# Writing the attention mask into the score banks with TensorE, in the second block of a fused two-block fp32 kernel

## The chip, the cores and the metric

One Trainium2 chip, one of its cores. The metric is the device time of one execution in microseconds. The kernel before was timed in three runs, and its median is what the change is measured against.

## The reference, cut to what matters

Two blocks run one after the other on 256 tokens of width 1024, all in fp32. The first block (convolution, neighbourhood attention, a dense and a mixture-of-experts feed-forward) isn't touched. The second block has two layers. Each layer has windowed attention over the tokens and a context of 256 tokens, beside a chunked mLSTM scan:

```python
s_win = jnp.einsum('bnqhgd,bnkhd->bhgnqk', qb, kw).astype(jnp.float32) * scale
valid = (jnp.abs(qpos - kpos) <= WINDOW) & (kpos >= 0) & (kpos < T)
s_win = jnp.where(valid, s_win, -jnp.inf)
s_ctx = jnp.einsum('bnqhgd,bchd->bhgnqc', qb, kc).astype(jnp.float32) * scale
p = jax.nn.softmax(jnp.concatenate([s_win, s_ctx, s_sink], axis=-1), axis=-1)
```

There are 8 query heads of width 64, a window of 128 tokens to either side, and a learned sink score per head. In the first layer (not in the second, which is the last) the context's own tokens are queries too; they attend to the 256 context keys alone, without a mask.

## The kernel before, in words

Each engine has its own program, written out in order, and the engines are held together by semaphores. PSUM is used as eight banks of 128 x 512 fp32. On TensorE, `fill(key, bank, read_by)` (L382 on) waits until the former content of a bank has been read, by the semaphore and value that the former user named in `read_by`; the other engines wait with `tile(...)` until a bank is full. Products are issued through the helper `mm` (its line in the profile is L403); a product in fp32 is two matmul instructions in the trace.

**The pairs.** The attention of the second block goes by pairs, (layer, i, qt): heads i and i + 4 together, and one tile of 128 queries. The first layer has 16 pairs (i = 0 to 3, qt = 0 to 3), the second has 8 (qt = 0 and 1). Pairs with qt below 2 are queries of x: they have 512 keys and a mask. Pairs with qt of 2 or 3 are context queries: 256 keys and no mask. In the text a pair is counted from 0 within its layer, so pair n of the first layer has a mask if n mod 4 is 0 or 1.

**The rounds.** A pair is worked on over several rounds (20 in the first layer, 12 in the second). In round n:
- TensorE (from L882) transposes the probabilities of pair n - 2 (L895, banks 5 and 6, 8 or 4 transposes), writes the scores of pair n into banks 3 and 4 (two products with 64 rows each, one per head), and multiplies the turned probabilities of pair n - 3 with the values (bank 2 or 7). Then it issues the round's share of the projections for the mLSTM part: of 48 shares in the first layer and 40 in the second. A share is two products of 512 columns or four of 256, and eight products fill one chunk, in bank 0 or 1.
- VectorE (from L2084) first takes pair n - 1: sum of the exponentials (L2093), reciprocal (L2094), and scaling of the probabilities in place (L2098). Then pair n: it adds the mask to both banks of scores and writes the result to SBUF (L2111), takes the maximum of it (L2114), or straight from PSUM where there is no mask (L2116), and combines it with the sink (L2119). Up to two pieces of the mLSTM convolution (L1906, L1909) follow.
- ScalarE (from L1384) first copies the projection chunks that TensorE finishes in round n (`copies_until`, L1354 and L1361), each of which waits for its chunk. Then it copies the transposed pair n - 2 out of PSUM (L1395), and computes for each of the two heads of pair n the sink's exponential (L1406) and the scores' (L1408), with the row sum read out behind it. An exponential table is loaded ahead of the first of a layer.

Engines work through their own programs strictly in this order. Banks 3 and 4 of a masked pair are given back by `att_scored`, which L2111 raises; those of a pair without a mask by `att_exp`, which the two exponentials raise. The masked scores lie in `prob2_flat` (two pairs in turn), where the exponentials, the scaling and the transposes work on them in place. Ahead of writing there, VectorE waits for the transposes of pair n - 2.

The weights come over SP's queue into a ring of slots, each 1 MB unit waiting until its slot is free. `con` holds constants, among them the identity `ident` and `win_mask` (2 x 512 columns, 0 or -1e30).

Of the kernel before, what the change touches and what calls it, by code (L numbers as in the profile page):

```python
# [8 lines left out]
ALU = mybir.AluOpType  # L9
ACT = mybir.ActivationFunctionType  # L10
AX = mybir.AxisListType


P = 128
T = 256
TT = T // P
# [8 lines left out]
DH = 64  # L25
# [134 lines left out]
def build(nc, weights, params, consts, x_t, ctx_t, p_t, rel, out):  # L160
    with ExitStack() as ctx:
# [63 lines left out]
        def slot_view(slot):  # L225
# [67 lines left out]
            qk_weighted qk_turned keys_turned keys_weighted inter_scaled state_out mh_num mh_out  # L293
            mz_copied mo_copied
            mh_sumsq mh_std mh_normed mh_mixed
            att_scored att_max att_exp att_prob att_turned att_out x_added
            pad_zeroed dve_order""".split()
        s = {n: ctx.enter_context(nc.semaphore(n)) for n in names}
        weights_in = [ctx.enter_context(nc.semaphore(f"weights_in{i}")) for i in range(MOE_SLOTS)]
# [76 lines left out]
        def _(eng):  # L376
# [505 lines left out]
            def block2_attention(l):  # L882
                items = att_pairs(l)
                eng.wait_ge(s["rope_out"], 5 * (l + 1))
                eng.wait_ge(s["vg_out"], 4 * (l + 1))
                for n in range(att_rounds(l)):
                    if 2 <= n < len(items) + 2:
                        item = items[n - 2]
                        k = ATT[item]
                        eng.wait_ge(s["att_prob"], k)  # L890
                        for half in range(2):
                            o = fill(("at",) + item + (half,), 5 + half, (s["att_turned"], 2 * k - 1 + half))
                            for kt in range(4 if item[2] < TT else 2):
                                at = (2 * (k % 2) + half) * 2 * T + kt * P
                                last = eng.transpose(o[:, kt * P:kt * P + P], prob2_flat[:, at:at + P], ident)  # L895
                            last.then_inc(bank_full[5 + half], 1)
                    if n < len(items):
                        _, i, qt = items[n]
                        k = ATT[items[n]]
                        keys = slice(0, 2 * T) if qt < TT else slice(T, 2 * T)  # L900
                        cols = slice(0, 2 * T) if qt < TT else slice(0, T)
                        read_by = (s["att_scored"], k) if qt < TT else (s["att_exp"], 2 * k)
                        for half in range(2):
                            p0 = DH * half
                            o = fill(("as",) + items[n] + (half,), 3 + half, read_by)
                            mm(o[:, cols], aq[p0:p0 + DH, i, qt * P:qt * P + P], ak[p0:p0 + DH, keys], True, True)\
                                .then_inc(bank_full[3 + half], 1)
                    if 3 <= n < len(items) + 3:
                        _, i, qt = items[n - 3]
                        k = ATT[items[n - 3]]  # L910
                        eng.wait_ge(s["att_turned"], 2 * k)
                        b = 2 if i % 2 else 7
                        if qt == 0:
                            o2 = fill(("ao", l, i), b, (s["att_out"], CC * l + i + 1))
                        kts = 4 if qt < TT else 2
                        for kt in range(kts):
                            vt = kt if qt < TT else TT + kt
                            for half in range(2):
                                at = (2 * (k % 2) + half) * 2 * T + kt * P
                                last = mm(o2[DH * half:DH * half + DH, qt * P:qt * P + P],  # L920
                                          vtok[:, vt, DH * half:DH * half + DH], pt2_flat[:, at:at + P],
                                          kt == 0, kt == kts - 1)
                        if qt == (3 if l == 0 else 1):
                            last.then_inc(bank_full[b], 1)
                    yield
# [250 lines left out]
        def _(eng):  # L1176
# [207 lines left out]
            def block2_attention(l):  # L1384
                items = att_pairs(l)
                for n in range(att_rounds(l)):
                    yield
                    if 2 <= n < len(items) + 2:
                        item = items[n - 2]
                        k = ATT[item]  # L1390
                        w = 2 * T if item[2] < TT else T
                        for half in range(2):
                            o = tile(eng, "at", *item, half)
                            at = (2 * (k % 2) + half) * 2 * T
                            eng.activation(pt2_flat[:, at:at + w], o[:, 0:w], ACT.Copy).then_inc(s["att_turned"], 1)  # L1395
                    if n < len(items):
                        _, i, qt = items[n]
                        k = ATT[items[n]]
                        w = 2 * T if qt < TT else T
                        eng.wait_ge(s["att_max"], k)  # L1400
                        for half in range(2):
                            bias = rmax[:, k % 4, half:half + 1]
                            at = (2 * (k % 2) + half) * 2 * T
                            pr = prob2_flat[:, at:at + w]
                            src = pr if qt < TT else tile(eng, "as", *items[n], half)[:, 0:w]
                            eng.activation(esink[:, k % 4, half:half + 1], par[:, PC(f"sink{l}", i + CC * half)],  # L1406
                                           ACT.Exp, bias=bias)
                            eng.activation(pr, src, ACT.Exp, bias=bias, accum_out=rsum[:, k % 4, half:half + 1])\  # L1408
                                .then_inc(s["att_exp"], 1)
# [125 lines left out]
        def _(eng):  # L1535
# [547 lines left out]
            def block2_attention(l):  # L2083
# [4 lines left out]
                for n in range(att_rounds(l)):  # L2088
                    if 1 <= n < len(items) + 1:
                        k = ATT[items[n - 1]]  # L2090
                        w = 2 * T if items[n - 1][2] < TT else T
                        eng.wait_ge(s["att_exp"], 2 * k)
                        link(eng.tensor_tensor(rsum[:, k % 4, :], rsum[:, k % 4, :], esink[:, k % 4, :], ALU.add))  # L2093
                        link(eng.reciprocal(rinv[:, k % 4, :], rsum[:, k % 4, :]))  # L2094
                        for half in range(2):
                            at = (2 * (k % 2) + half) * 2 * T
                            pr = prob2_flat[:, at:at + w]
                            ins = eng.tensor_scalar(pr, pr, rinv[:, k % 4, half:half + 1], None, ALU.mult)  # L2098
                        ins.then_inc(s["att_prob"], 1)
                    if n < len(items):  # L2100
                        _, i, qt = items[n]
                        k = ATT[items[n]]
                        for half in range(2):
                            tile(eng, "as", *items[n], half)
                            if n >= 2:
                                tile(eng, "at", *items[n - 2], half)
                        sinks = nsink[:, l, :].rearrange("p (a b) -> p b a", a=2)[:, i, :]
                        if qt < TT:
                            at = 2 * (k % 2) * 2 * T
                            pr = prob2_flat[:, at:at + 4 * T].rearrange("p (a b) -> p a b", b=2 * T)  # L2110
                            eng.tensor_tensor(pr, ps[:, 3:5, :], rows(con[:, CN("win_mask", qt * 2 * T, 2 * T)], 2),  # L2111
                                              ALU.add).then_inc(s["att_scored"], 1)
                            eng.wait_ge(s["att_scored"], k)
                            link(eng.tensor_reduce(rmax[:, k % 4, :], pr, AX.X, ALU.max, negate=True))  # L2114
                        else:
                            eng.tensor_reduce(rmax[:, k % 4, :], ps[:, 3:5, 0:T], AX.X, ALU.max, negate=True)\  # L2116
                                .then_inc(s["att_scored"], 1)
                            eng.wait_ge(s["att_scored"], k)
                        eng.tensor_tensor(rmax[:, k % 4, :], rmax[:, k % 4, :], sinks, ALU.min)\  # L2119
                            .then_inc(s["att_max"], 1)  # L2120
                    if n >= 4 and items[n - 4][2] == last_qt:
                        i = items[n - 4][1]
                        o = tile(eng, "ao", l, i)
                        eng.tensor_tensor(mix2[i][:, 0:w_out], o[:, 0:w_out], azs[:, i, 0:w_out], ALU.mult)\
                            .then_inc(s["att_out"], 1)
                    yield
# [260 lines left out]
```

## Time and profile before

| | |
|---|---|
| median of three timed runs | 2316.63 us (2313.66 to 2316.77) |
| the profiled execution, its own time | 2323.17 us |
| its span in the trace | 2321.4 us |
| TensorE, matmuls | 2130.8 us busy, 92% of the span |
| TensorE, weight loads (they overlap) | 1487.2 us, 64% |
| VectorE | 658.4 us, 28% |
| ScalarE | 379.5 us, 16% |
| GpSimd | 24.1 us, 1% |
| mean granted clock of TensorE | 0.960 of 2.4 GHz |

The profile is of one execution. Its times are in microseconds from the start of the span. L403 and such are lines of the kernel. PE is TensorE's matmuls, PEld its weight loads, DVE is VectorE, ACT is ScalarE. The two stretches with attention pairs begin at about 1689.5 and 2075.1.

### The profile page before, as it was taken

What the parts mean: (1) busy time and instruction counts of PE and PEld (TensorE: products, weight loads), DVE (VectorE), ACT (ScalarE), POOL (GpSimd) and SP (SyncE); (2) the same over time, 40 slices, a digit from 0 to 9 for tenths busy, and PEclk for the clock granted to TensorE, in tenths of its full rate; (3) what the DMA queues carried; (4) which work ended last, traced back from release to release, by engine and by line L of the source; (5) the groups of instructions that cost most, each with busy time, mean ns of one, the idle gap of its engine ahead of it and who ended that gap; (6) DMA issues with size and microseconds to landing.
All of it is one profiled execution on the core that took longest, in us unless ns stands there. A gap on an engine that the chain in (4) does not pass through costs nothing. (4 is left out here: it accounts for less than half of the span.)

```text
span 2321.4 us, 34241 instructions
## 1 busy us (share of the span) xinstructions
PE 2130.8 (92%) x14816; PEld 1487.2 (64%) x14816; DVE 658.4 (28%) x1520; ACT 379.5 (16%) x896; POOL 24.1 (1%) x16
## 2 busy tenths in 40 slices
PE   7799999998989999999999999997999888899767
PEld 6668888876677656666666665553545666476656
DVE  2933000048331101111111111014145355325353
ACT  1042000012321000000000000002043322123222
POOL 1001000000000000000000000000000000000000
PEclk9889999998989999999999999997999999999889
DMA  8464344424516999999999999990201111132100
GB/s 301 151 216 147 141 149 149 159 102 166 191 68 259 420 420 420 420 420 420 420 420 420 420 420 420 417 403 27 91 37 55 37 37 37 68 114 73 54 19 19
DMA packets 71929, 506.58 MB, mean 218 GB/s; under 512 B 7776, under 2 KB 9824, under 8 KB 11232
## 3 DMA queue, kind: packets, MB, share of 16 engines
q1 hardware_dynamic: 69296, 497.18, 54.0%
q0 software_dynamic: 1152, 4.19, 0.8%
q8 instruction: 120, 1.97, 0.3%
q10 hardware_dynamic: 1328, 2.97, 0.3%
q14 instruction: 33, 0.27, 0.0%
HBM read 503.27 MB, written 1.05 MB: 217 GB/s over the span
## 5 line engine op out<-in xcount | busy, mean ns | idle before, releaser
L403 PE MATMUL ps<-work,ring 128*128 128x256 f32 (+1 forms) x2048 | 586.9, 445 | 18.1 <-DVE work L1878 12.0
L403 PE MATMUL ps<-work 128*32 128x256 f32 (+4 forms) x5432 | 506.4, 397 | 75.9 <-ACT work L1444 32.8
L403 PE MATMUL ps<-xc,ring 128*128 128x256 f32 x2368 | 520.6, 381 | 8.3 <-DVE xc L1574 7.1
L403 PEld LDWEIGHTS ps<-work,ring 128*128 128x128 f32 x2048 | 390.5, 193 | 192.2 <-issue 144.4
L403 PEld LDWEIGHTS ps<-xc,ring 128*128 128x128 f32 x2368 | 451.0, 191 | 82.3 <-DMA ring<-weights 10.6
L403 PEld LDWEIGHTS ps<-work 128*32 128x32 f32 (+3 forms) x5432 | 289.2, 125 | 249.6 <-issue 164.6
L403 PE MATMUL ps<-ring,work 128*32 128x256 f32 (+3 forms) x3832 | 419.2, 440 | 7.9 <-ACT work L1195 5.9
L403 PEld LDWEIGHTS ps<-ring,work 128*32 128x32 f32 (+1 forms) x3832 | 225.9, 124 | 143.9 <-issue 94.0
L1768 DVE TENSOR_TENSOR work<-work,ps 128x256 f32<-128x256 f32 x42 | 17.7, 421 | 455.7 <-ACT work L1289 455.7
L1289 ACT ACTIVATE work<-ps 128x256 f32<-128x256 f32 x42 | 16.1, 384 | 638.8 <-PE ps L403 638.8
L403 PE MATMUL ps<-work,con 128*128 128x256 f32 (+1 forms) x278 | 91.0, 479 | 30.9 <-DVE work L1600 14.2
L1600 DVE SCALAR_TENSOR_TENSOR work<-work,par 128x256 f32<-128x256 f32 x240 | 95.2, 473 | 0.0
L403 PEld LDWEIGHTS ps<-work,con 128*128 128x128 f32 x278 | 57.9, 215 | 57.0 <-issue 42.4
L1753 DVE TENSOR_TENSOR work<-ps,work 128x512 f32<-128x512 f32 x68 | 47.0, 692 | 105.5 <-PE ps L403 105.3
L1849 DVE TENSOR_TENSOR work<-work,ps 128x256 f32<-128x256 f32 x22 | 9.3, 421 | 205.9 <-ACT work L1327 205.9
L1327 ACT ACTIVATE work<-ps 128x256 f32<-128x256 f32 x22 | 8.4, 384 | 207.7 <-PE ps L403 207.7
L1909 DVE SCALAR_TENSOR_TENSOR work<-work,par 128x512 f32<-128x512 f32 (+1 forms) x64 | 39.7, 678 | 0.0
L1782 DVE TENSOR_TENSOR work<-work 128x512 f32<-128x512 f32 x14 | 9.7, 692 | 99.0 <-ACT work L1295 99.0
L403 PEld LDWEIGHTS ps<-con,work 128*128 128x128 f32 x208 | 27.8, 201 | 12.1 <-issue 12.1
L895 PEld LDWEIGHTS ps<-con,work 128*128 128x128 f32 x160 | 17.9, 141 | 26.2 <-issue 23.5
L895 PE MATMUL ps<-con,work 128*128 128x128 f32 x160 | 22.2, 276 | 13.1 <-ACT work L1395 12.0
L1785 DVE TENSOR_TENSOR work<-work,ps 128x512 f32<-128x512 f32 x14 | 9.6, 687 | 78.2 <-PE ps L403 78.2
(225 smaller groups left out, 1068.2 us busy)
## 6 DMA issues: line engine op xcount, KB each, us to landing
ring<-weights SPq DMA_DIRECT2D x303, 1024.0 KB, 17.3
work<-weights SPq DMA_DIRECT2D x168, 1024.0 KB, 21.7
work<-rel POOLq DMA_DIRECT2D x8, 512.0 KB, 11.6
con<-consts ACTq DMA_DIRECT2D x1, 1368.0 KB, 10.0
xc<-x_t SPq DMA_DIRECT2D x1, 1024.0 KB, 7.5
xc<-ctx_t ACTq DMA_DIRECT2D x1, 1024.0 KB, 21.5
out<-work SPq DMA_DIRECT2D x1, 1024.0 KB, 3.9
par<-params SPq DMA_DIRECT2D x1, 872.0 KB, 9.0
```

The costliest lines, as they stand in the source:

```text
L403: ins = eng.matmul(o, lhs, rhs, start=start, stop=stop, **kw)
L895: last = eng.transpose(o[:, kt * P:kt * P + P], prob2_flat[:, at:at + P], ident)
L1289: eng.activation(pair_s[:, n % 2, :], o[:, 0:GW], ACT.Silu).then_inc(s["pair_silu"], 1)
L1327: eng.activation(silu_sb[:, g % 2, c, :], ps[:, b, 0:T], ACT.Silu).then_inc(s["ffn_silu"], 1)
L1600: ins = eng.scalar_tensor_tensor(out=conv_acc[:, j, :], in0=src, scalar=w, in1=conv_acc[:, j, :], op0=ALU.mult, op1=ALU.add)
L1753: return eng.tensor_tensor(r, o.rearrange("p (a b) -> p a b", b=T), r, ALU.add)
L1768: eng.tensor_tensor(pair_a[:, n % 2, :], pair_s[:, n % 2, :], o[:, GW:2 * GW], ALU.mult)\
L1782: eng.tensor_tensor(v, v, rows(gate_row, 2), ALU.mult).then_inc(s["first_weighted"], 1)
L1785: eng.tensor_tensor(act_sb[:, c % 2], v, o.rearrange("p (a b) -> p a b", b=T), ALU.mult)\
L1849: eng.tensor_tensor(act_sb[:, g % 2, c, :], silu_sb[:, g % 2, c, :], ps[:, 4 + 2 * (g % 2) + c, T:2 * T], ALU.mult).then_inc(s["ffn_act"], 1)
L1909: ins = eng.scalar_tensor_tensor(out=acc, in0=src, scalar=w, in1=acc, op0=ALU.mult, op1=ALU.add)
```

## The change

For a pair with a mask TensorE writes the mask into each of the two banks first (identity times the 512 columns of `win_mask`, opening the accumulation), and the scores' product accumulates on top of it. VectorE's add is gone: the maximum reads both banks in PSUM, 512 or 256 columns of each. Both exponentials read PSUM for every pair and write the probabilities to SBUF. Both banks are given back by the second exponential of the pair. The semaphore `att_scored` is gone, and so are VectorE's waits for the transposes of pair n - 2.

```diff
@@ -899,12 +899,14 @@
                         k = ATT[items[n]]
                         keys = slice(0, 2 * T) if qt < TT else slice(T, 2 * T)
                         cols = slice(0, 2 * T) if qt < TT else slice(0, T)
-                        read_by = (s["att_scored"], k) if qt < TT else (s["att_exp"], 2 * k)
+                        both = [fill(("as",) + items[n] + (half,), 3 + half, (s["att_exp"], 2 * k)) for half in range(2)]
+                        if qt < TT:
+                            for half in range(2):
+                                mm(both[half], ident, con[:, CN("win_mask", qt * 2 * T, 2 * T)], True, False)
                         for half in range(2):
                             p0 = DH * half
-                            o = fill(("as",) + items[n] + (half,), 3 + half, read_by)
-                            mm(o[:, cols], aq[p0:p0 + DH, i, qt * P:qt * P + P], ak[p0:p0 + DH, keys], True, True)\
-                                .then_inc(bank_full[3 + half], 1)
+                            mm(both[half][:, cols], aq[p0:p0 + DH, i, qt * P:qt * P + P], ak[p0:p0 + DH, keys],
+                               qt >= TT, True).then_inc(bank_full[3 + half], 1)
@@ -1402,7 +1404,7 @@
                             pr = prob2_flat[:, at:at + w]
-                            src = pr if qt < TT else tile(eng, "as", *items[n], half)[:, 0:w]
+                            src = tile(eng, "as", *items[n], half)[:, 0:w]
@@ -2102,20 +2104,9 @@
                         for half in range(2):
                             tile(eng, "as", *items[n], half)
-                            if n >= 2:
-                                tile(eng, "at", *items[n - 2], half)
                         sinks = nsink[:, l, :].rearrange("p (a b) -> p b a", a=2)[:, i, :]
-                        if qt < TT:
-                            at = 2 * (k % 2) * 2 * T
-                            pr = prob2_flat[:, at:at + 4 * T].rearrange("p (a b) -> p a b", b=2 * T)
-                            eng.tensor_tensor(pr, ps[:, 3:5, :], rows(con[:, CN("win_mask", qt * 2 * T, 2 * T)], 2),
-                                              ALU.add).then_inc(s["att_scored"], 1)
-                            eng.wait_ge(s["att_scored"], k)
-                            link(eng.tensor_reduce(rmax[:, k % 4, :], pr, AX.X, ALU.max, negate=True))
-                        else:
-                            eng.tensor_reduce(rmax[:, k % 4, :], ps[:, 3:5, 0:T], AX.X, ALU.max, negate=True)\
-                                .then_inc(s["att_scored"], 1)
-                            eng.wait_ge(s["att_scored"], k)
+                        w = 2 * T if qt < TT else T
+                        link(eng.tensor_reduce(rmax[:, k % 4, :], ps[:, 3:5, 0:w], AX.X, ALU.max, negate=True))
                         eng.tensor_tensor(rmax[:, k % 4, :], rmax[:, k % 4, :], sinks, ALU.min)\
                             .then_inc(s["att_max"], 1)
```

`link` makes the next instruction of VectorE wait for the one that it wraps.

## Rows read from the trace of the kernel before

**Rows 1.** The page, shares of the span: busy us, share, instructions.

```profile
PE 2130.8 (92%) x14816; PEld 1487.2 (64%) x14816; DVE 658.4 (28%) x1520; ACT 379.5 (16%) x896; POOL 24.1 (1%) x16
```

**Rows 2.** Windows: length, PE, PEld, DVE, ACT, POOL busy (instructions), PEclk, DMA share, GB/s.

```profile
1689.50:1822.90 133.40, 121.81 (x577) 68.90 (x578) 71.78 (x151) 48.33 (x146) 0.00 (x0) 0.97 0.13 48
2075.10:2161.80 86.70, 82.20 (x410) 52.74 (x410) 46.18 (x88) 31.99 (x81) 0.00 (x0) 1.00 0.17 62
```

**Rows 3.** Waits of TensorE, whole span: total us, times, longest.

```profile
PE ps L895 <- ACT work L1395: 12.0, 11, 1.3
...
PE ps L403 <- ACT work L1408: 2.8, 4, 0.8
```

**Rows 4.** Timeline, TensorE, first layer's scan: start, us, operation, [idle before].

```profile
1844.08 1.88 PE L403 MATMUL ps<-work,con 128*128 128x512 f32 x4
...
1845.80 0.38 PE L403 MATMUL ps<-work 128*128 128x128 f32 x2
```

**Rows 5.** VectorE by line: duration ns min/median/max, first and last start.

```profile
L2111 DVE TENSOR_TENSOR work<-ps,con x16: 1214/1218/1225, 1692.8 to 2137.4; 128x1024 f32<-128x1024 f32 x16
...
L1962 DVE TENSOR_REDUCE work<-ps x8: 1223/1224/1225, 1846.1 to 2251.3; 128x8 f32<-128x1024 f32 x8
```

**Rows 6.** Timeline, ScalarE and TensorE, second layer, rounds 4 and 5.

```profile
2113.70 0.60 ACT L1354 ACTIVATE work<-ps 128x512 f32<-128x512 f32 x1 [6.68 <-PE ps L403]
2114.19 1.08 ACT L1395 ACTIVATE work<-ps 128x512 f32<-128x512 f32 x2
2114.93 1.07 PE L895 MATMUL ps<-con,work 128*128 128x128 f32 x8 [1.27 <-ACT work L1395]
2115.15 0.30 ACT L1406 ACTIVATE small<-par,small 128x1 f32<-128x1 f32 x1
2115.33 0.73 ACT L1408 ACTIVATE work<-work,small 128x512 f32<-128x512 f32 x1
...
2115.93 2.15 PE L403 MATMUL ps<-work 64*128 64x512 f32 x20
...
2116.84 0.20 ACT L1408 ACTIVATION_READ_ACCUMULATOR work<-work,small 128x1 f32 x1
```

**Rows 7.** Timeline, first layer, pairs 4, 8, 9: next scores' start, last exponential's end.

```profile
1723.80 1.72 PE L403 MATMUL ps<-work 64*128 64x512 f32 x12
...
1724.94 0.20 ACT L1408 ACTIVATION_READ_ACCUMULATOR work<-work,small 128x1 f32 x1
...
1752.99 1.72 PE L403 MATMUL ps<-work 64*128 64x512 f32 x12
...
1753.65 0.20 ACT L1408 ACTIVATION_READ_ACCUMULATOR work<-work,small 128x1 f32 x1
...
1762.10 1.29 PE L403 MATMUL ps<-work 64*128 64x256 f32 x12
...
1762.80 0.20 ACT L1408 ACTIVATION_READ_ACCUMULATOR work<-work,small 128x1 f32 x1
```

**Rows 8.** Timeline, first rounds of the first layer, then of the second.

```profile
1694.20 1.13 PE L403 MATMUL ps<-work 64*128 64x512 f32 x4
...
1698.53 0.19 ACT L1408 ACTIVATION_READ_ACCUMULATOR work<-work,small 128x1 f32 x1
...
1699.15 0.88 DVE L2098 TENSOR_SCALAR work<-work,small 128x512 f32<-128x512 f32 x2
...
1700.08 1.09 PE L895 MATMUL ps<-con,work 128*128 128x128 f32 x8 [1.12 <-DVE work L2098]
...
2081.58 1.13 PE L403 MATMUL ps<-work 64*128 64x512 f32 x4
...
2084.20 0.18 ACT L1408 ACTIVATION_READ_ACCUMULATOR work<-work,small 128x1 f32 x1
```

**Rows 9.** Windows around a low clock in the first layer, columns as in rows 2.

```profile
1735.00:1738.00 3.00, 1.25 (x10) 1.03 (x12) 0.95 (x4) 3.00 (x10) 0.00 (x0) 1.00 0.00 0
1738.00:1742.00 4.00, 4.00 (x22) 2.51 (x22) 3.83 (x11) 2.12 (x8) 0.00 (x0) 0.57 0.02 4
```

More of the change, by code:

```diff
@@ L295, in build @@
             mh_sumsq mh_std mh_normed mh_mixed
-            att_scored att_max att_exp att_prob att_turned att_out x_added
+            att_max att_exp att_prob att_turned att_out x_added
             pad_zeroed dve_order""".split()
```

## The prediction

> **What bounds the kernel now.** I read the page's shares first: TensorE's matmuls are busy 92% of the span, VectorE 28%, ScalarE 16% [rows 1]. The chain that ended last names only some 2% of the span, so it doesn't help. The windows over the two stretches in which the attention pairs run come next [rows 2]: in the first layer's 133.4 us TensorE is busy 121.8 us at a granted clock of 0.97, in the second layer's 86.7 us it is busy 82.2 us at 1.00, while VectorE is busy in only about half of each. So TensorE stands idle 11.6 + 4.5 = 16.1 us there, and the stretches are its own. The waits say what that idle time is: 12.0 us in 11 waits before the transposes, for ScalarE's copy of the previous turned pair (L1395) [rows 3]; a few fall at other steps. Such a wait is not the end of the pair's arithmetic: ScalarE's queue holds a copy of a finished projection chunk (L1354) ahead of it, and that copy waits for TensorE's last projection product of the round [rows 6]. TensorE ends its round, ScalarE copies, and only then may the transposes start. More work for TensorE inside the round moves both ends and fills nothing.
>
> **What it removes.** 16 pairs have a mask (8 in each layer). In each VectorE loses the add of 1.22 us and its gap, 1.25 us from one start to the next. The maximum now reads PSUM; another reduction of 1024 elements from PSUM takes 1.22 us [rows 5], what the one from SBUF in the same pair takes, so that edit costs nothing. VectorE's 20 us cover nothing that TensorE waits for, but for the first pair (below). The exponential from PSUM isn't in this trace at 512 elements: from SBUF it takes 0.73 us, a plain copy of 512 from PSUM 0.60 us [rows 6]. I take no change, with ends of -0.13 and +0.05 us for each; two for each of the ten pairs that a new wait follows, that is -2.6 to +1.0 us.
>
> **What it adds: the masks.** Two products for each pair, 128 x 128 weights against 512 columns in fp32. The trace has exactly two such products in another step (ones against the diagonals): four instructions, started at 1844.08, and the next group starts at 1845.80, so 1.72 us for two [rows 4]. Each is two instructions of 0.43 us; weight loads hide beneath. 16 x 1.72 = 27.5 us, all on the path, since nothing in these stretches bounds but TensorE. If a part were hidden the low end would be the 16.1 us of idle time taken off; I exclude that because of the order told above, and keep 0.3 us either side for the masks themselves.
> The Trainium skill (TensorE: Matmul & The Clock Gate, Back-to-back issue gap) gives 216 ns between matmuls of 512 columns at full clock, by which all 32 mask products would cost an estimated 6.9 us and not 27.5; its page FP8 and Floating Point Precision (TensorE Precision Notes) says that true fp32 makes four passes, which brings the estimate to 27.6 us. The row decides, and agrees with the second.
>
> **What it adds: a wait.** Banks 3 and 4 were given back when the add had read them. Now they are given back only when both exponentials of the pair have, and TensorE's next pair (masks, or scores where it has none) waits for that. Queued behind it on TensorE are the scores, the values' products and the round's projection products; VectorE's next maximum and ScalarE's next exponentials wait for those. ScalarE runs the exponentials of pair n behind the copy of the chunk and the turned copy. Rows 6 show such a round, the second layer's pair 4: copy at 2113.70, turned copies at 2114.19, exponentials from 2115.15, the second ends at 2116.84 + 0.20 = 2117.04. TensorE makes its transposes meanwhile (2114.93) and starts the next scores at 2115.93. Hereafter it would stand until 2117.04 plus the 0.05 us that pass from an end to a start that waited for it (VectorE's scaling ends at 1700.03, the transposes start at 1700.08 [rows 8]): 1.16 us. ScalarE's end hangs on TensorE's own last projection product, so neither the earlier maximum nor the later masks changes this distance.
> The same subtraction in the first layer (pairs counted from 0) [rows 7], pair 4: 1725.14 - 1723.80 + 0.05 = 1.39; pair 8: 1753.85 - 1752.99 + 0.05 = 0.91; pair 9: 1763.00 - 1762.10 + 0.05 = 0.95. Five more pairs have rows of the same pattern: pair 13 of the first layer gives 0.47, pairs 3 to 6 of the second 0.91, 1.16 (the one shown), 1.16 and 0.68. Pairs 5 and 12 of the first layer and 1 and 2 of the second get no wait: no chunk ends late in their round, and their exponentials then hang on a maximum that comes 1.25 us earlier. The last pair of the second layer has none behind it.
> The first two pairs are special [rows 8]. Pair 0: the exponentials end at 1698.53 + 0.19 = 1698.72, hereafter 1.25 earlier, 1697.47 (VectorE starts on that pair when ScalarE lets it, at 1692.8 as before). TensorE comes to pair 1 at 1694.20 + 1.72 = 1695.92 and waits 1.6 us; the 1.12 us that it waited for the scaling before the transposes at 1700.08 goes, so 0.5 net. Pair 1: TensorE's products ended at 1700.08 - 1.12 = 1698.96 with a chunk done. ScalarE then copies it (0.49) and runs the exponentials (1.89, both from rows 6), 2.4 us after that end; TensorE's transposes start about 0.2 before that end and take 1.0, so a wait of 1.6. It was covered before by the late start. In the second layer pair 0 gets nothing: 2084.38 - 1.25 = 2083.13 against 2081.58 + 1.72 = 2083.30 [rows 8].
> First layer 0.5 + 1.6 + 1.39 + 0.91 + 0.95 + 0.47 = 5.8; second 3.9; together 9.7 us, ends 5 and 13.
>
> **Sum.** 27.5 + 9.7 = 37.2 us. The profiled execution took 2323.17 us (span 2321.4), so it would be 2360.4. It stands 6.5 us above the median of the three timed runs, and the sum is of parts that don't share that difference: 2316.6 + 37.2 = 2353.8 us. What follows the attention moves along: in both layers the scan begins behind TensorE's own products, and no DMA is near (the stretches move 48 and 62 GB/s [rows 2]).
>
> **The clock.** It is the largest unknown. In the first layer TensorE was busy only 1.25 of 3.00 us around two waits (1735 to 1738), and right behind it the granted clock reads 0.57 over 4 us, a stretch at 1.2 GHz in place of 2.4, which costs 4 x 0.43 = 1.7 us [rows 9]. A second such place makes the 0.97 of the window. A single wait such as the 1.27 us at 2114.93 [rows 6] brings no fall, as the second layer's 1.00 shows. The change puts a second wait beside the first behind pairs 1, 4 and 9, and 4 and 5 of the second layer. The clock may fall at none to all five, 0 to 8.5 us, and the two falls of today may shift away, -3.4 us. I take zero, as these nearly cancel.
>
> **Rivals.**
> - *The clock falls at each new double wait.* 37.2 + 5 x 1.7 = 45.7, or 2362. For: 1.16 beside 1.27 makes 2.4 us idle, against 1.75 where it fell [rows 9]. Against: the idle time must lie close together, and the transposes stand between the two waits. 0.13. The Trainium skill (the same TensorE page, HAM oscillation — how this bites in real kernels) tells of waits between bursts that bring the clock down every time; here only some did.
> - *No new wait worth the name*, the exponentials being over in time: 27.5, or 2344. Against: rows 6 and 7. 0.08.
> - *A mask product costs one instruction*, as a transpose against the same identity does: 16 x 0.86 = 13.8 + 9.7, or 2340. Against: the trace's plain fp32 products are pairs. 0.03. By the single-pass gap of the Trainium skill's TensorE page (Back-to-back issue gap) it would be 6.9 in place of 13.8, or an estimated 2333.
> - *Faster: the chain of score, VectorE and ScalarE paces the rounds*, so that TensorE's masks lie in its idle time and each pair gains 1.25: 2316.6 - 20 = 2297. It decides once the chain leaves TensorE idle for more than 1.72 us a round; it leaves 16.1 / 32 = 0.5. 0.03.
>
> **Chances.** The forecast 0.73, its own range 2348 to 2360 (from the ends of the waits and of the exponential, and one fall of the clock more or less, added crosswise). To hold 8 in 10 the range takes in the case without waits and half of the clock's case: 2343 to 2363. About 0.2% (4.6 us) is what a measurement of this kernel can tell from no change. Faster by more 0.03, within 0.01, slower 0.96.
>
> **What would show it.** TensorE gets 64 more matmul instructions of 128 x 512 in the two stretches, 0.43 us apart, L2111 is gone, and VectorE's busy time falls by 20 us. The waits of TensorE for the exponentials (L1408) grow from 2.8 us in 4 waits [rows 3] to some 14 us in 14, and the wait for L2098 is gone. The stretches last about 20 and 18 us longer. I'm wrong if the masks take other than 1.7 us a pair, if TensorE's total idle time in the stretches shrinks, if the waits for L1395 shrink as masks are added, or if the clock of the stretches moves by more than 0.02.

## The result, and the profile after

The changed kernel takes 2358.5 us in the median of 4 runs (2356.6 to 2361.5) against 2316.7 before: 1.0188 times as long, 95% interval 1.0176 to 1.0201, or 42 us more by the medians and 44 by the ratio. The forecast was 37.2 us more (2353.8), its own range 2348 to 2360.

The page of the changed kernel, first lines (span, then busy us, share of the span and instructions):

```profile
span 2354.8 us, 34371 instructions
...
PE 2152.4 (91%) x14880; PEld 1494.0 (63%) x14880; DVE 642.0 (27%) x1504; ACT 377.9 (16%) x896; POOL 24.1 (1%) x16
```

TensorE has the 64 instructions more, VectorE has lost 16 instructions. VectorE's busy time is 16.4 us lower over the whole span and 18.5 us lower in the two stretches below, where the prediction said 20; part of the difference over the span lies ahead of the change. To see where the time went I cut both traces at the same two places: from the first product of a layer's first pair to the first product of the scan behind it. Windows of the kernel before (columns as in [rows 2]):

```profile
1689.51:1829.64 140.13, 128.55 (x608) 74.81 (x609) 71.78 (x151) 49.09 (x148) 0.00 (x0) 0.98 0.13 46
2075.17:2175.00 99.83, 95.40 (x480) 64.30 (x481) 52.02 (x103) 33.07 (x84) 0.00 (x0) 1.00 0.17 64
```

and of the changed kernel:

```profile
1681.75:1842.52 160.77, 143.56 (x640) 79.83 (x641) 62.43 (x143) 48.26 (x148) 0.00 (x0) 0.98 0.11 40
2088.23:2208.31 120.08, 111.91 (x513) 70.12 (x513) 42.86 (x95) 32.25 (x84) 0.00 (x0) 0.99 0.15 53
```

The stretches grew by 20.6 and 20.3 us, 40.9 together. What lies between them took 245.5 and 245.7 us, what follows 146.4 and 146.5. So the whole loss is in the two stretches, as forecast. (The two spans differ by only 33.4 us since the profiled execution of the kernel before came to its first pair 7.8 us later than that of the changed one, ahead of any changed instruction. That covers the 6.5 us that the profiled execution stood above the median, which the prediction left out of its sum. The eight profiles of the experiments come to that place between 1680.7 and 1684.9.)

Waits of TensorE in the changed kernel, whole span (total us, times, longest); L1410 and L1397 are the lines that were L1408 and L1395 before:

```profile
PE ps L403 <- ACT work L1410: 13.4, 14, 1.6
...
PE ps L895 <- ACT work L1397: 12.0, 11, 1.3
```

Beside [rows 3]: the waits for the exponentials went from 2.8 us in 4 to 13.4 us in 14, those for the turned copy stayed at 12.0 us in 11. Adding 28 us of products to TensorE has filled next to none of its idle time: of the 16.0 us before, only the wait for the scaling (1.12 us, [rows 8]) is gone. Here is the second layer's pair 4 again, the round of [rows 6], in ScalarE and TensorE of the changed kernel:

```profile
2136.61 0.60 ACT L1356 ACTIVATE work<-ps 128x512 f32<-128x512 f32 x1 [9.57 <-PE ps L403]
2137.11 1.08 ACT L1397 ACTIVATE work<-ps 128x512 f32<-128x512 f32 x2
2138.06 0.31 ACT L1408 ACTIVATE small<-par,small 128x1 f32<-128x1 f32 x1
...
2139.09 0.70 ACT L1410 ACTIVATE work<-ps,small 128x512 f32<-128x512 f32 x1
2139.66 0.22 ACT L1410 ACTIVATION_READ_ACCUMULATOR work<-ps,small 128x1 f32 x1
...
2137.84 1.06 PE L895 MATMUL ps<-con,work 128*128 128x128 f32 x8 [1.27 <-ACT work L1397]
2140.03 1.75 PE L403 MATMUL ps<-con 128*128 128x512 f32 x2 [1.12 <-ACT work L1410]
```

ScalarE comes to the chunk's copy late, as TensorE ends its round late; then the same queue runs off as before. The exponentials end at 2139.88, and the masks of the next pair start 0.15 us behind (the prediction had taken 0.05). The exponential from PSUM takes 0.70 us where the one from SBUF took 0.73, within the ends that were set. These two small differences nearly cancel: from the chunk's copy to the next pair's start it is 2140.03 - 2136.61 = 3.42 us, where the prediction had 3.39. Right behind these two waits the clock falls (windows, columns as in [rows 9]):

```profile
2136.00:2140.00 4.00, 1.64 (x10) 0.85 (x9) 0.09 (x1) 3.27 (x9) 0.00 (x0) 1.00 0.00 0
2140.00:2144.00 4.00, 3.97 (x6) 1.41 (x8) 1.12 (x4) 0.00 (x0) 0.00 (x0) 0.57 0.00 0
```

### The profile page after: what moved, and what is told of

It is laid out like the page before. It is cut to its first block and busy times, and to the rows that moved or that the text cites. A ratio compares the mean times of both kernels' runs of the same rounds, so it can differ in the third digit from the quotient of the medians.

```text
span 2354.8 us, 34371 instructions
## 1 busy us (share of the span) xinstructions
PE 2152.4 (91%) x14880; PEld 1494.0 (63%) x14880; DVE 642.0 (27%) x1504; ACT 377.9 (16%) x896; POOL 24.1 (1%) x16
## 3 DMA queue, kind: packets, MB, share of 16 engines
HBM read 503.27 MB, written 1.05 MB: 214 GB/s over the span
## 5 line engine op out<-in xcount | busy, mean ns | idle before, releaser
L403 PE MATMUL ps<-work 128*32 128x256 f32 (+4 forms) x5432 | 497.9, 394 | 78.1 <-ACT work L1446 32.7
L403 PEld LDWEIGHTS ps<-xc,ring 128*128 128x128 f32 x2368 | 450.8, 191 | 83.5 <-DMA ring<-weights 11.6
L403 PE MATMUL ps<-con 128*128 128x512 f32 x80 | 40.7, 637 | 10.6 <-ACT work L1410 9.0
L2109 DVE TENSOR_REDUCE small<-ps 128x2 f32<-128x1024 f32 (+1 forms) x24 | 25.1, 1046 | 48.6 <-PE ps L403 48.6
```

The costliest lines, as they stand in the source:

```text
L403: ins = eng.matmul(o, lhs, rhs, start=start, stop=stop, **kw)
L2109: link(eng.tensor_reduce(rmax[:, k % 4, :], ps[:, 3:5, 0:w], AX.X, ALU.max, negate=True))
```

## The experiments

Eight kernels, each with a profile and timed against the kernel before on its chip. The ratio and its 95% interval come from the timed runs; the quotient of two medians can differ from it by 0.001, that is 2 us. The stretches are cut as above; they exclude what varies elsewhere. Each comes from a single profile, so how much a stretch varies from one execution to the next isn't shown. The last column has the waits for the exponentials and for the turned copy alone; the 1.1 us wait for the scaling is in the kernel before and in that kernel with ScalarE's other order, and 2.4 us long in maximum twice.

| kernel | ratio to before | stretches, us | TensorE's waits there: exponentials / turned copy, us |
|---|---|---|---|
| before | 1 | 140.1 + 99.8 = 240.0 | 2.8 / 12.0 |
| changed | 1.0188 (1.0176 to 1.0201) | 160.8 + 120.1 = 280.9 | 13.4 / 12.0 |
| masks added | 1.0123 (1.0108 to 1.0138) | 153.2 + 113.8 = 267.0 | 3.2 / 12.0 |
| no masks | 1.0070 (1.0053 to 1.0087) | 147.7 + 105.4 = 253.1 | 16.7 / 12.0 |
| maximum twice | 1.0007 (0.9998 to 1.0016) | 142.6 + 99.8 = 242.5 | 4.0 / 12.0 |
| ScalarE's other order, before | 0.9908 (0.9895 to 0.9921) | 124.6 + 94.6 = 219.3 | 0 / 0 |
| ScalarE's other order, changed | 1.0034 (1.0022 to 1.0047) | 138.6 + 108.6 = 247.1 | 1.3 / 0 |
| scores first | 1.0184 (1.0155 to 1.0214) | 161.1 + 120.2 = 281.3 | 13.5 / 12.0 |
| narrow mask | 1.0100 (1.0077 to 1.0122) | 150.5 + 109.5 = 259.9 | 15.8 / 12.0 |
| narrow mask, ScalarE's other order | 0.9968 (0.9956 to 0.9980) | 130.6 + 100.2 = 230.9 | 3.7 / 0 |

**Masks added.** The products alone, without the later release of the banks; VectorE keeps its add:

```diff
+                        both = [fill(("as",) + items[n] + (half,), 3 + half, read_by) for half in range(2)]
+                        if qt < TT:
+                            for half in range(2):
+                                mm(both[half], ident, con[:, CN("win_mask", qt * 2 * T, 2 * T)], True, False)
...
-                            mm(o[:, cols], aq[p0:p0 + DH, i, qt * P:qt * P + P], ak[p0:p0 + DH, keys], True, True)\
+                            mm(o[:, cols], aq[p0:p0 + DH, i, qt * P:qt * P + P], ak[p0:p0 + DH, keys], qt >= TT, True)\
```

> The kernel before, with TensorE writing the mask into both banks ahead of the scores; VectorE still adds the mask too (masked places get it twice) and still gives the banks back. No new wait. My theory (TensorE's time is all on the path): 16 pairs at 1.82 to 1.88 us, as the changed kernel's trace has them, +29 us, 2346, with TensorE's waits for L1395 still at 12 us. Rival (the chain of VectorE and ScalarE paces the rounds, and TensorE's idle 16 us take part of the masks): +13 us or less, with those waits nearly gone.

2345.5 us against 2314.6 on that chip, 30.9 us more by the medians and 28.5 by the ratio; the stretches grew by 27.0 us. The waits in its trace:

```profile
PE ps L895 <- ACT work L1399: 12.0, 11, 1.3
```

Not a microsecond of the 12.0 was filled, so the rival falls. What the masks do fill is the 1.1 us wait for the first pair's scaling: it is gone here too, though VectorE still adds the mask. The second layer, which has no other difference, grew by 13.93 us for 8 pairs: 1.74 us each, near the 1.72 of [rows 4] and not the 1.82 to 1.88 that I had expected here.

**No masks.** The changed kernel without its mask products, so with the later release and without VectorE's add; its attention isn't masked:

```diff
-                        if qt < TT:
-                            for half in range(2):
-                                mm(both[half], ident, con[:, CN("win_mask", qt * 2 * T, 2 * T)], True, False)
...
-                               qt >= TT, True).then_inc(bank_full[3 + half], 1)
+                               True, True).then_inc(bank_full[3 + half], 1)
```

> The changed kernel with the mask products left out, so the attention isn't masked: it keeps the later release of the banks, the maximum and the exponential from PSUM, and VectorE's missing add. My theory: only the new waits remain, +10 to +12 us over the kernel before (9.7 of the prediction, and some more at pair 1, as TensorE comes to it 1.7 us earlier): 2327 to 2329, waits for the exponentials some 14 us. Rival (the 41 us are all the masks' and the clock's): within 3 us of the kernel before.

2331.2 us, by the ratio 16 us more, so the new wait is real; but that is 4 us over the expectation, and the waits for the exponentials are 16.7 us where 14 were expected. 13.1 us of it lie in the stretches. Two waits of pair 1 are longer than with masks, since TensorE comes to them 1.7 us earlier:

```profile
1688.64 2.08 PE L403 MATMUL ps<-work 64*128 64x512 f32 x4 [3.14 <-ACT work L1407]
...
2084.55 1.13 PE L403 MATMUL ps<-work 64*128 64x512 f32 x4 [1.43 <-ACT work L1407]
```

(first and second layer). In the changed kernel the masks' own time hides 1.9 and 1.4 us of these, so masks and wait are not quite additive: 27.0 + 13.1 = 40.1 us of stretches apart, and 40.9 together with one more fall of the clock. The rest of the excess is in the scan, of which more at the end.

**Maximum twice.** In the kernel before:

```diff
                             link(eng.tensor_reduce(rmax[:, k % 4, :], pr, AX.X, ALU.max, negate=True))
+                            link(eng.tensor_reduce(rmax[:, k % 4, :], pr, AX.X, ALU.max, negate=True))
```

> The kernel before with VectorE's maximum of each masked pair taken twice, 16 x 1.25 = 20 us more of VectorE work in the middle of the chain from scores to exponentials. My theory (that chain is hidden, but for the first pair of the first layer): +1 to +3 us. Rival (the chain paces the rounds, and what VectorE saves is worth its full 20 us): +20 us.

1.6 us more by the ratio (2.3 by the medians, 2.5 in the stretches), an interval that still holds no change, for 20 us of VectorE work in the chain. All of it that a wait shows is the first pair's (1.1 before, now 2.4) and the waits for the exponentials (2.8, now 4.0):

```profile
PE ps L403 <- ACT work L1408: 4.0, 5, 1.1
PE ps L895 <- DVE work L2098: 2.4, 1, 2.4
```

So the VectorE work that the change removes was worth next to nothing.

**ScalarE's other order**, in the kernel before and in the changed one. One line moves, so that ScalarE runs the turned copy and the exponentials of round n ahead of the chunk copies of that round:

```diff
             def block2_attention(l):
                 items = att_pairs(l)
                 for n in range(att_rounds(l)):
-                    yield
                     if 2 <= n < len(items) + 2:
...
                                 .then_inc(s["att_exp"], 1)
+                    yield
```

> The kernel before, with ScalarE's program in another order: in round n it copies the turned pair and computes the exponentials first, and copies the projection chunk that TensorE finishes in that round after them. My theory (the waits for L1395 and L1408 come from the chunk's copy that stands ahead of them in ScalarE's queue): both kinds of wait nearly gone, -12 to -16 us, 2301 to 2305. Rival (ScalarE is late by its own work): waits move to the chunk's copies or to the scaling and the time stays within 4 us.

2295.3 us against 2314.6, 19 us less by the medians and 21 by the ratio, more than the 12 to 16 expected. Both kinds of wait are gone. Part of the second layer in ScalarE and TensorE:

```profile
2087.43 0.71 ACT L1407 ACTIVATE work<-work,small 128x512 f32<-128x512 f32 x1
...
2088.94 0.18 ACT L1407 ACTIVATION_READ_ACCUMULATOR work<-work,small 128x1 f32 x1
2090.70 0.60 ACT L1354 ACTIVATE work<-ps 128x512 f32<-128x512 f32 x1 [1.57 <-PE ps L403]
...
2090.49 1.04 PE L895 MATMUL ps<-con,work 128*128 128x128 f32 x8
2091.46 1.72 PE L403 MATMUL ps<-work 64*128 64x512 f32 x12
```

The exponentials are over 1.4 us before TensorE's next transposes start, and the chunk's copy stands behind them and keeps nobody. The stretches shrank by 20.7 us: 14.8 us of waits, 3.4 us for the two falls of the clock that are gone (the stretch now reads 1.00), and 2.5 us of seams, told below.

> The changed kernel with ScalarE's other order (turned copy and exponentials of round n ahead of the copy of the chunk that TensorE finishes in that round). My theory (both the old waits for L1397 and the new ones for L1410 come from the chunk's copy ahead in ScalarE's queue): both go but for pair 1's 1.6 us, 25 us of waits are gone with the clock's falls between them, and only the masks stay: 28 to 30 us over the kernel before in the same order (2295), 2322 to 2326, some 35 us below the changed kernel. Rival (the later release of the banks costs by itself, as the pair's own arithmetic is too long for a round): waits for L1410 of 8 us or more stay, 2332 or more.

2324.7 us against 2316.7 on that chip, inside the expected 2322 to 2326. By the stretches it lies 33.7 us under the changed kernel and 27.9 us over the kernel before in the same order; 1.3 us of wait are left, for pair 0's exponentials; the expectation had 1.6 us at pair 1, which is gone. TensorE is busy in all of both windows but for that wait:

```profile
1681.75:1820.32 138.57, 137.28 (x640) 78.95 (x641) 62.38 (x143) 50.23 (x148) 0.00 (x0) 1.00 0.13 46
2066.40:2174.96 108.56, 108.56 (x512) 69.93 (x513) 42.55 (x95) 33.66 (x84) 0.00 (x0) 1.00 0.17 59
```

So, but for these 1.3 us, the later release costs only because ScalarE's queue holds the chunk's copy in front of the exponentials. This pair is also the cleanest price of the masks: 27.9 us, of which 0.2 is the exchange of the 1.1 us wait for one of 1.3, leaves 27.7 us or 1.73 us a pair.

**Scores first.** The changed kernel, the products swapped:

```diff
                         for half in range(2):
                             p0 = DH * half
-                            mm(both[half][:, cols], aq[p0:p0 + DH, i, qt * P:qt * P + P], ak[p0:p0 + DH, keys],
-                               qt >= TT, True).then_inc(bank_full[3 + half], 1)
+                            last = mm(both[half][:, cols], aq[p0:p0 + DH, i, qt * P:qt * P + P], ak[p0:p0 + DH, keys],
+                                      True, True)
+                            if qt >= TT:
+                                last.then_inc(bank_full[3 + half], 1)
+                        if qt < TT:
+                            for half in range(2):
+                                mm(both[half], ident, con[:, CN("win_mask", qt * 2 * T, 2 * T)], False, True,
+                                   skip_group_check=True).then_inc(bank_full[3 + half], 1)
```

> The changed kernel with the two products swapped: the scores open the bank, the mask is added behind. Same columns, same waits. The changed kernel has 1.81 to 1.88 us from a pair's masks to its scores where the prediction had 1.72. Theory A (the tenth of a microsecond comes with going from the 128-row masks to the 64-row scores): masks 1.72 us again behind the scores, 1 to 2 us faster than the changed kernel. Theory B (it comes with starting after a wait): the same sum in another place, the changed kernel's time within 1 us.

The interval (1.0155 to 1.0214) holds both theories' times, so the median of 2360.9 us decides nothing; the stretches do, 281.3 us against 280.9. Theory A, that the step from 128-row to 64-row products costs a tenth, forecast 1 to 2 us less, and falls. By the stretches theory B's time came true, but not its cause, as the first three rows below have 1.82 us from masks to scores without a wait. What the 1.88 and 1.82 mean is seen in three rows of the changed kernel's second layer, without a wait:

```profile
2104.55 1.04 PE L895 MATMUL ps<-con,work 128*128 128x128 f32 x8
2105.42 1.88 PE L403 MATMUL ps<-con 128*128 128x512 f32 x4
2107.24 1.13 PE L403 MATMUL ps<-work 64*128 64x512 f32 x4
```

and three with one:

```profile
2125.29 1.04 PE L895 MATMUL ps<-con,work 128*128 128x128 f32 x8
2127.19 1.96 PE L403 MATMUL ps<-con 128*128 128x512 f32 x4 [0.86 <-ACT work L1410]
2129.07 1.13 PE L403 MATMUL ps<-work 64*128 64x512 f32 x4
```

From transposes to scores 2.69 us pass in the first, 3.78 in the second, 1.09 more for a wait that the profile puts at 0.86. The groups overlap at their seams (0.17 us there, by ends that the profile models), and the first products behind a wait start less tightly (1.88 for 1.82). A wait ahead of masks costs 0.23 us more than its idle time. Ahead of scores without masks it costs less: from the transposes to the round's projection products 3.04 us pass in the kernel before without a wait, and 3.99 in the one with no masks, 0.95 more for a wait of 0.86. The rows of both:

```profile
2105.20 1.04 PE L895 MATMUL ps<-con,work 128*128 128x128 f32 x8
...
2108.24 5.42 PE L403 MATMUL ps<-work,ring 128*128 128x512 f32 x12
...
2108.16 1.04 PE L895 MATMUL ps<-con,work 128*128 128x128 f32 x8
2110.06 2.15 PE L403 MATMUL ps<-work 64*128 64x512 f32 x20 [0.86 <-ACT work L1407]
2112.15 5.42 PE L403 MATMUL ps<-work,ring 128*128 128x512 f32 x12
```

Without masks the step from transposes to scores is 2091.46 - 2090.49 = 0.97 us long in the rows of ScalarE's other order above, so masks without a wait cost 2.69 - 0.97 = 1.72.

**Narrow mask.** Of the 512 columns only the 128 of the other query tile's keys hold anything but zero. As above, with

```diff
-                                mm(both[half], ident, con[:, CN("win_mask", qt * 2 * T, 2 * T)], False, True,
+                                mm(both[half][:, (1 - qt) * P:(2 - qt) * P], ident, con[:, CN("win_mask", qt * 2 * T + (1 - qt) * P, P)], False, True,
                                    skip_group_check=True).then_inc(bank_full[3 + half], 1)
```

> As the run before, but the mask product covers only the 128 columns in which the mask isn't zero. If the price of the masks is TensorE's columns, they fall from 29 us to some 7 to 8 (four instructions of 0.11 us a pair), 21 us below the changed kernel, 2336 to 2339, with waits of 13 to 15 us for the exponentials. Rival (instructions, weight loads or the switch set the price): less than 12 us of it comes back.

2340.5 us, 20.4 us under scores first, the kernel that it was made from, on the same chip, and 20.9 us under the changed kernel in the stretches. That is 1.5 us above the expected 2336 to 2339. Of the 20.9 us the masks' columns are 16 x (1.73 - 0.54) = 19.0; the clock falls once in these stretches and three times in the changed kernel's, and the waits are 2.4 us longer. The columns set most of the price, so the rival falls. But a narrow mask in the trace is 0.54 us a pair, not 0.43 (here in the run with ScalarE's other order):

```profile
2079.28 0.71 PE L403 MATMUL ps<-con 128*128 128x128 f32 x4
2079.82 0.59 PE L403 MATMUL ps<-work,ring 128*128 128x512 f32 x1
```

The waits grew to 15.8 us, above the expected 13 to 15, as TensorE comes to the second pair earlier again.

> Narrow mask behind the scores, with ScalarE's other order. Theory: TensorE's masks are a pure addition of 7 to 8 us to the kernel before in ScalarE's new order (2295): 2302 to 2304, since the 20 us that VectorE saves are worth nothing there either. Rival (once ScalarE's waits are gone VectorE's chain matters, and its saving pays): 2297 or less.

2309.5 us against 2316.7. That beats the kernel before, but not the one with ScalarE's order alone: the ratios are 0.9968 and 0.9908. The stretches are 11.6 us longer, 9 us of narrow masks and 2.6 us of waits, where the theory had 7 to 8 us and no wait. The absolute time missed its range by 5.5 us; it and the 2295 that the range was set from were run on different chips, and some 2 to 3 us lie outside the stretches. Once TensorE's waits are gone VectorE's saving is worth nothing either, which the rival denied.

## Why the prediction was right, and where it was not

**The bound, and that nothing is filled:** right, but for one wait. Of TensorE's 16 us of idle time the masks took only the 1.1 us wait for the first scaling. Masks added and the unchanged 12.0 us show it.

**VectorE's saving worth nothing:** right, by maximum twice, whose 20 us cost 1.6, and by the price of the masks, which is the same with VectorE's add kept (masks added, 1.74 us a pair) and without it (the two kernels with ScalarE's other order, 1.73).

**The masks, 27.5 us:** right, 27.7 us. Each product is two instructions (64 more in all), so the rival with one is out as well.

**The new wait, 9.7 us:** right in its mechanism and as idle time. There are 10 new waits, as counted, and at the pairs that were named: 10.2 us, with 0.3 us more in the four old ones and without the 1.1 us for the scaling, 9.4 us in all. The largest difference is pair 0, 1.28 us where the prediction had 1.6. It was under-sized as time, as the subtraction of ends and starts leaves out what the overlap at a seam is worth, 0.23 us for a wait ahead of masks. Seven of the ten stand ahead of masks and three ahead of scores without one, so 7 x 0.23 + 3 x 0.09 = 1.9 us more. This is read off the rows and fits the remainder. No masks bears it out: its net 12.8 us of new waits cost 13.1 us in the stretches, with as many falls of the clock as before, so the excess shows where masks stand behind the waits. Why masks lose more than scores at such a seam isn't shown.

**The clock, taken as zero:** this is the term that missed. It was taken that new falls and falls that shift away cancel. The first layer kept its two, and the second layer has one where it had none, 1.7 us, behind a wait of 1.27 and one of 1.12 us. Of the five places named this is the only one at which it fell; behind pair 5 of the same layer, with waits of 1.05 and 1.12 us, it didn't. So the rival in which the clock falls at all five was not what happened.

That it fell just once more is partly luck, as the same two waits don't bring the fall each time. In the kernel with no masks the second layer's pair 4 has waits of 1.27 and 1.13 us, at 2118.8 and 2121.0, and the clock stays up (columns as in [rows 9]):

```profile
2118.00:2122.00 4.00, 2.04 (x12) 1.18 (x12) 1.02 (x4) 2.88 (x9) 0.00 (x0) 1.00 0.00 0
2122.00:2126.00 4.00, 4.00 (x31) 3.43 (x30) 3.89 (x8) 0.00 (x0) 0.00 (x0) 1.00 0.32 61
```

In its first layer it falls elsewhere than before, among others behind waits of 1.05 and 0.91 us. What decides it isn't shown by these runs.

In sum: 27.7 + 9.4 + 1.7 + 1.9 = 40.7 us, where the stretches grew by 40.9 and the forecast had 37.2. The medians give 41.8. The miss is 4 us, half in the seams and half in the clock, inside the forecast's own range. The upper end of that range is the plain sum of the single upper ends (3.3 for the waits, 1.7, 1.0 and 0.3 make 6.3); if "added crosswise" means the root of the squares, it would be 2357.7, and the measured 2358.5 lies above that.

**The rival of Back-to-back issue gap** (the Trainium skill, TensorE: Matmul & The Clock Gate), 6.9 us for the masks by the section's gap of an isolated matmul, is out; the trace has 27.7, with which the four passes of FP8 and Floating Point Precision (TensorE Precision Notes) agree.

## What to carry to other kernels

Ask of an engine's idle time what ends it. Here nearly every wait of the bound engine began when it had finished its own round, so more work for it moved the wait and filled next to nothing, while one line moved in another engine's queue took 21 us off. A buffer that is to be read by a later step is given back behind everything that stands ahead of that step in its engine's queue, so look at the order of the queue, not at the length of the step. Moving work from an engine with time to spare to the one that bounds cost its full price here, though it made the chain shorter.

## What the runs showed of the hardware

A fp32 product of 512 columns costs 0.43 us an instruction, but one of 128 columns costs 0.135 us (0.54 for four), more than a quarter.

The scan between the two stretches, the same instructions in all, took 245.5 us in the kernel before and 248.6 us in the one with masks added, with a granted clock of 0.94 and 0.92. Its windows, of the kernel before:

```profile
1829.64:2075.17 245.53, 215.54 (x881) 143.90 (x880) 99.44 (x258) 63.00 (x137) 0.00 (x0) 0.94 0.17 60
```

and of masks added:

```profile
1837.07:2085.62 248.55, 218.47 (x881) 145.51 (x880) 99.41 (x258) 63.06 (x137) 0.00 (x0) 0.92 0.17 60
```

TensorE is busy 2.9 us longer there with the same 881 instructions. In the other profiles it took 245.7 to 248.5 us. So moving a stretch in time, without touching it, can be worth 3 us in this kernel, more than some of the differences studied here; a part is better compared by its own stretch than by the whole. What decides on which of the two a kernel gets was not tried.
